# Differential attention: row groups from the last to the first

## What was changed

The order of the groups becomes 3, 2, 1, 0. Where the program named group 0 as the first, or groups 0 and 1 as the early ones, it now goes by that order. The first half of the tokens in the feed-forward products becomes tokens 256 to 511 (groups 2 and 3), as it was for the other products already.

```diff
@@ token_half
-            half = half if v is ffn_hT else 1 - half
+            half = 1 - half
@@
-        diff_units = [(h, q) for q in range(NT) for h in range(DIFF_H)]
+        GROUP_ORDER = (3, 2, 1, 0)
+        diff_units = [(h, q) for q in GROUP_ORDER for h in range(DIFF_H)]
@@ group_at
-            q, rest = divmod(n - 4 - after, 4)
-            return q if rest == 0 and 0 <= q < NT else None
+            i, rest = divmod(n - 4 - after, 4)
+            return GROUP_ORDER[i] if rest == 0 and 0 <= i < NT else None
@@ row_tile_at
-            return early if early is not None and early < 2 else late if late is not None and late >= 2 else None
+            return early if early in GROUP_ORDER[:2] else late if late in GROUP_ORDER[2:] else None
@@ out_product
-                if q == 0:
+                if len(w_out) == c:
                     w_out.append(weights("out")[0])
@@ TensorE, differential attention
-                    if q == NT - 1:
-                        pe.wait_ge(dve_free, mark["ffn turned", 1])
+                    if q == GROUP_ORDER[-1]:
+                        pe.wait_ge(dve_free, mark["ffn turned", GROUP_ORDER[1]])
                         fast_product(0, shares=(0,))
@@ out_added
-                if q == c == 0:
+                if (q, c) == (GROUP_ORDER[0], 0):
                     dve.wait_ge(x_reloaded, 16)
@@ quarter, in fast_results
-                    half = token if fast_weights[n][4] == "ffn" else 1 - token
+                    half = 1 - token
```

## The program it belongs to

```python
def one_block(args):                       # 128 query rows; 4 heads, 2 maps each
    allowed = chunk_allowed(q_idx, k_idx)  # chunks of 64, causal
    logits = einsum('bhqmd,bhmkd->bhmqk', qb, k_t) * scale + bias
    probs = softmax(where(allowed, logits, NEG_INF), axis=-1)
    attn = probs[:, :, 0] - lam * probs[:, :, 1]
    return einsum('bhqk,bhkd->bhqd', attn, v_t)
o = rms_norm(o, out_g) * (1.0 - lam_init)
...
x = x + concatenate([y_mla, y_diff], axis=-1) @ w_out
x = x + conv_ffn(rms_norm(x, ffn_norm_g), w_gate, w_up, conv_w, conv_b, w_down)
```

## The kernel as it stood

| what | value |
|---|---|
| median of 3 runs | 2234.51 us (2233.76 to 2235.17) |
| profiled execution, span from its first to its last instruction | 2231.8 us |
| TensorE matmuls busy | 2070.2 us, 93% of the span |
| VectorE busy | 1176.4 us, 53% |
| ScalarE busy | 455.5 us, 20% |
| chain that ended last | PE 78%, DVE 12%, DMA 3%, SPq 2%, issue 2%, ACT 2% |
| differential attention up to the second feed-forward step | about 246 to 377 us of the span |

### Its profile

The page is one execution under the profiler, slowest core; times in us unless marked ns, Lnnn a source line. Parts: engine busy times, 40 slices in busy tenths (PEclk is TensorE's granted clock), DMA queues, the critical chain, the costliest instruction groups (busy, mean ns, idle before and its releaser), DMA issues.

```text
span 2231.8 us, 24694 instructions
## 1 busy us (share of the span) xinstructions
PE 2070.2 (93%) x9182; PEld 1329.6 (60%) x9182; DVE 1176.4 (53%) x2107; ACT 455.5 (20%) x944; POOL 133.6 (6%) x175
## 2 busy tenths in 40 slices
PE   8999798999999999998999999999996999999782
PEld 4445455888888745444787588888854333333230
DVE  2785665766676523387787367776446221121114
ACT  2226540110000011225212454411010100000003
POOL 1000000000000000000000143300000010010000
PEclk9999899999999999999999999999997999999996
DMA  8137503322131313211123000042445999999995
GB/s 263 62 106 266 213 1 61 111 103 76 39 141 67 118 40 113 67 47 38 38 77 113 0 2 1 2 154 77 168 198 212 381 426 427 425 427 427 426 391 233
DMA packets 98605, 364.72 MB, mean 163 GB/s; under 512 B 9500, under 2 KB 18129, under 8 KB 86705
## 3 DMA queue, kind: packets, MB, share of 16 engines
q1 hardware_dynamic: 88929, 340.62, 39.8%
q0 software_dynamic: 9456, 22.38, 2.9%
q10 hardware_dynamic: 96, 0.08, 0.0%
HBM read 357.01 MB, written 17.57 MB: 168 GB/s over the span
## 4 chain that ended last, share of the span: by engine, by line
PE 78%; DVE 12%; DMA 3%; SPq 2%; issue 2%; ACT 2%; DVEq 0%; POOL 0%; ACTq 0%; POOLq 0%
PE bank L763 52%; PE bank L1577 9%; PE bank L1570 6%; PE bank L829 3%; DMA mem<-in_w_up 2%; PE bank L1251 2%; SPq L3168 2%; PE bank L1004 1%; PE bank L874 1%; PE bank L1551 1%; DMA mem<-in_w_down 1%; DVE mem L2199 1%; PE bank L1385 1%; DVE mem L1702 1%; DVE mem L1697 1%
## 5 line engine op out<-in xcount | busy, mean ns | idle before, releaser
L763 PE MATMUL bank<-mem 128*128 128x256 f32 (+7 forms) x5048 | 1339.2, 427 | 17.3 <-ACT mem L2637 9.5
L763 PEld LDWEIGHTS bank<-mem 128*128 128x128 f32 (+2 forms) x5048 | 928.9, 191 | 380.2 <-issue 256.0
L1577 PE MATMUL bank<-mem 128*64 128x512 f32 x1152 | 259.0, 605 | 27.1 <-DMA mem<-in_w_up 10.0
L2637 ACT ACTIVATE mem<-bank 128x512 f32<-128x512 f32 (+4 forms) x277 | 140.1, 506 | 316.3 <-PE bank L763 152.1
L1577 PEld LDWEIGHTS bank<-mem 128*64 128x64 f32 x1152 | 83.3, 139 | 192.5 <-issue 179.4
L829 PE MATMUL bank<-mem 128*128 128x128 f32 (+1 forms) x740 | 120.3, 294 | 41.6 <-DVE mem L1857 16.9
L2573 DVE TENSOR_TENSOR mem<-mem,bank 128x512 f32<-128x512 f32 x19 | 13.1, 690 | 266.9 <-PE bank L1577 172.9
L829 PEld LDWEIGHTS bank<-mem 128*128 128x128 f32 (+1 forms) x740 | 88.1, 147 | 96.4 <-DVE mem L1857 42.0
L1570 PE MATMUL bank<-mem 128*128 128x512 f32 x288 | 127.0, 596 | 4.1 <-ACT mem L2953 4.1
L2771 ACT ACTIVATE mem<-bank 128x512 f32<-128x512 f32 (+1 forms) x62 | 36.3, 585 | 461.5 <-PE bank L763 459.8
L1570 PEld LDWEIGHTS bank<-mem 128*128 128x128 f32 x288 | 53.5, 189 | 73.7 <-issue 68.4
(11 more groups left out here) (375 smaller groups left out, 1722.2 us busy)
## 6 DMA issues: line engine op xcount, KB each, us to landing
mem<-in_w_gate SPq DMA_DIRECT2D x35, 2048.0 KB, 23.1
mem<-in_w_up SPq DMA_DIRECT2D x35, 2048.0 KB, 25.2
mem<-in_w_down SPq DMA_DIRECT2D x34, 2048.0 KB, 26.7
mem<-in_w_in SPq DMA_DIRECT2D x18, 2048.0 KB, 7.9
mem<-in_w_ada SPq DMA_DIRECT2D x12, 2048.0 KB, 9.0
mem<-in_w_out SPq DMA_DIRECT2D x4, 2048.0 KB, 13.3
mem<-in_w_ple_gate SPq DMA_DIRECT2D x2, 2048.0 KB, 7.8
mem<-in_w_br_att SPq DMA_DIRECT2D x2, 2048.0 KB, 7.8
```

The source lines that it names most:

```text
L763: last = pe.matmul(o, l, r, start=(i == 0), stop=(i == len(pairs) - 1))
L1577: last_ = pe.matmul(o[here, :], lhs[:, k, here], w[:, k, cols], start=(k == 0), stop=(k == kk - 1))
L2637: C(act.activation(dst, src, ACT.Copy), act_free)
```

## Expected

The stage was taken as bound by the TensorE's fixed order, with no work removed. +7 us at the start and -7.3 later, nothing from the drain, summed to about zero: 2234 us, range 2227 to 2240 us.

## Timing with the edit

Run time stayed within half a per cent, up by 0.39%.

| kernel | median of its runs | beside it, before | ratio to before |
|---|---|---|---|
| changed order, first comparison | 2244.74 us (2243.78 to 2245.72) | 2234.14 us (2233.73 to 2235.17) | 1.0039 (1.0027 to 1.0050) |
| changed order, second comparison | 2244.15 us (2242.44 to 2247.30) | 2235.32 us (2233.20 to 2242.87) | 1.0036 (1.0026 to 1.0046) |

The unchanged kernel has longer executions too: beside the later runs 13 of its 41 took 2238.4 to 2242.9 us, the others 2233.2 to 2236.7, and the profile before is one of the shorter kind.

What follows compares the result with a forecast made beforehand.

Steps and rivals of the forecast that it cites:

- Long units first cost 7 us at the start: First stretch, up to the first out product: long units placed there make it grow from 32.6 to about 40 us.
- 4 us for the filling: Start of the stage: filling the pipeline with long units was put at 4 us slower.
- 1.3 us more for each of four long turns: Turns at the start: a turn of long units estimated at 4.3 us against about 3 for short ones.
- Its price of 1.7 us for a long unit's two score maps: Start of the stage: two score maps at 0.43 us an entry, 1.7 us instead of about 0.4.
- Denser work at the start keeps the clock up: First stretch, whose clock was 0.84 before: denser work should keep it up; no separate size given.
- Later 7.3 us come back: Turns before the second group's products, that pair, turns before the third pair and values between it: together -7.3 us.
- The drain: From the third pair on (residual add, norm, turning, last pair, last group's norm): same sizes whichever group is last, gives nothing.
- Later work only shifts: Everything after the stage shifts by what the stage loses or gains; no size of its own.
- the halves only change names: Feed-forward layer: its token halves only change names; no cost or gain claimed.
- The strongest way to end slower: Late short units idle the TensorE between out products, its clock falls: about 2240 us; over 0.2% slower given 0.18.

## Looking back

### Why the prediction was wrong

The prediction was 2234 us, no change; the kernel took 2244.7. The main cause is the TensorE's clock in the stage that the change acts in, from differential attention up to the second feed-forward step: the changed order spends 27.3 us of it at half clock where the order before spent 13.7. With spare matmuls, whose results nobody reads, put into the TensorE's waits in this stage the clock stays at 1.00 in both orders, and the changed one takes 2236.4 us, the one before 2233.4: a difference of 3.0 us in place of about 10. By the traces, one execution of each, 6.8 of the stage's 10.1 us are the clock and 3.3 the order itself. In these executions 6.3 of the 6.8 lie behind the first group's out products, among the late short units: there filling shortens the changed order by 7.9 us (25.24 to 22.51, 23.70 to 20.77 and 23.46 to 21.18 us) and the order before by 1.65 us:

| stretch | before | after | before, waits filled | after, waits filled |
|---|---|---|---|---|
| start to first group's second product added | 48.97 | 58.85 | 46.57 | 55.99 |
| to the second group's | 25.86 | 25.24 | 25.86 | 22.51 |
| to the third group's | 25.18 | 23.70 | 23.53 | 20.77 |
| to the last group's | 21.17 | 23.46 | 21.18 | 21.18 |
| to the feed-forward restart | 9.78 | 9.79 | 9.78 | 9.79 |
| sum | 130.96 | 141.04 | 126.92 | 130.24 |

In the two filled columns the clock was 1.00 in every stretch. Where it was 1.00 without them too, the spare matmuls changed no length by more than 0.01 us (25.86, 21.17 and 9.78 us), so there filling a wait did not itself shorten or lengthen a stretch.

That the clock costs this much is shown by the timed runs too; that it costs it late is read from the profiled executions alone. All three profiled executions of the changed order whose late waits were left as they are have the three late falls, 20.5 us at half clock. But in the timed runs the changed kernel took 2241.7 us with only the late waits filled and 2238.3 with only the early ones, so there the early waits gave more (6 us against 3). How the executions that were not profiled share their loss between the start and the late part is not shown. Point by point:

- Long units first cost 7 us at the start. The direction was right, the size too small: 9.9 us in the traces, 9.4 with the clock held. With the clock held the first values come 10.2 us into the stage instead of 6.7, the next three turns take 12.1 us instead of 7.8, the fourth 6.7 instead of 5.5, and the rest gives the last 0.4. The prediction's own terms, 4 us for the filling and 1.3 us more for each of four long turns, add up to 9.2 us and were near this; its 7 was less. Its price of 1.7 us for a long unit's two score maps was too high: after the change the maps of the four long units took 5.35 us together, 1.3 for each.
- Denser work at the start keeps the clock up. Not shown: the start had 6.8 us at half clock, 10.2 in a second execution and 17.1 in one with a single early wait filled, against 10.2 in the one of the order before. The estimate of 7 us seems to have counted on a better clock there, for about the 2 us between 9.2 and 7.
- Later 7.3 us come back. With the clock held it is 6.1 us (3.35 and 2.76), near the forecast; in the changed kernel it was 2.1 (0.62 and 1.48). This is the step that failed: the return was summed at full clock, for exactly the part in which the TensorE would have less work between its waits. It missed by 5.2 us, the start by 2.9 and the drain by 2.3.
- The drain (the steps left after the third group's out products) has the same sizes and gives nothing. True at full clock (21.18 us in both filled kernels); in the changed kernel it cost 2.3 us more at a clock of 0.85. It began at full clock in both orders and had nearly the same waits (2.52, 0.33 and 1.72 us before, 2.52, 0.33 and 1.44 after); behind them the clock fell at 357.9 us in the changed kernel and did not fall in the profiled execution of the one before. So the same instructions behind the same waits need not take the same time.
- Later work only shifts, and the halves only change names: right, 1854.8 and 1854.9 us.
- The strongest way to end slower was named as this fall of the clock, at 2240 us. This is what came, though an end over 0.2% slower was given a chance of 0.18 only. It cost more than the 6 us named: the start was undersized too, and the drain lost 2.3 us.

The clock rows read as follows. Ahead of the first late fall, at 310.1 us, the TensorE waited 0.65, 0.20 and 1.02 us within 4 us, its scores being a quarter and its values two thirds as long as before; the second, at 334.0 us, came within a wait of 3.48 us for the VectorE, which had the second group's last add, the scaling of two norms and the normalising of one unit's maps to do; the third, at 357.9 us, came behind the drain's waits of 2.52 and 0.33 us. The Trainium skill, page "TensorE: Matmul & The Clock Gate", section "What's actually happening", puts it as a rule that the throttled state is the default and activity releases it. The trace agrees as far as each late fall stands at or behind waits, and with spare matmuls in them there is none (0 us at half clock in the stage); but the drain's waits in the order before brought none. The Trainium skill, page "TensorE: Matmul & The Clock Gate", section "A second HAM failure mode: psum-queue depth-cycling", tells of a kernel whose clock swung between the two levels because the TensorE idled briefly but often between groups. The trace agrees in that the clock fell and rose again three times in the late part; the waits ahead of the first of these falls were short, 1.02 us at most, those at the other two longer, 3.48 and 2.52 us.

What stays open: what decides whether the clock falls at a wait, as the drain's waits brought a fall in one order and none in the other; and what the order costs by itself. With the clock held it is 3.0 us by the medians and 3.3 in the stage, but 6.9 us between the shortest executions of the two filled kernels (2228.3 and 2235.2 us). How much of the 9.4 us at the start is the VectorE's longer scores and how much the longer path through the ScalarE's copies is open too; no run took one of them away.

### What to carry to other kernels

Moving work away from a stretch that waits anyway can lower the TensorE's clock there, and then the dense products behind the waits pay, as the last pair did here (13.8 to 15.3 us): ask of every stretch not only how long it is but what it leaves for the TensorE to do. When the TensorE's busy time rises between two traces with the same work (110.2 to 116.8 us here), read the granted clock by stretch before any wait. Spare matmuls in its waits are a cheap test of that, and a gain in themselves: some 8 us in the changed kernel, 1.8 in the one before.

### What the hardware showed

The same instructions do not always meet the same clock. The start of the changed order took 58.9 and 60.8 us in two executions of the same kernel and 63.2 us in one with a single wait of it filled, with 6.8, 10.2 and 17.1 us at half clock. In the drain the TensorE's waits were nearly the same before (2.5, 0.3 and 1.7 us) and after (2.5, 0.3 and 1.4 us), and the clock stayed at 1.00 before and was 0.85 after. What decides between the two is not shown by these runs.
